# State-space stage of a hybrid decoder step: the wait of GpSimd's B products for VectorE's C products is dropped

### What does this kernel compute?

```python
bbr = fr[..., None] * br - fi[..., None] * bi      # B, complex
bbi = fr[..., None] * bi + fi[..., None] * br
bur = jnp.einsum('blgc,gpc->blgp', ug, bbr)        # u through B
bui = jnp.einsum('blgc,gpc->blgp', ug, bbi)
...
pr, pi_, hr, hi = jax.vmap(scan_one, ...)(a_r, a_i, bur, bui)   # h[t] = a*h[t-1] + bu[t]
...
yc = (jnp.einsum('blgp,gcp->blgc', hr, c_re) - jnp.einsum('blgp,gcp->blgc', hi, c_im))
y = yc.reshape(bt, L, D_MODEL) + d_skip * uf
g = jax.nn.gelu(y)
out = g * jax.nn.sigmoid(g @ w_glu + b_glu)
```

### Which lines change?

One wait of GpSimd goes. For batches 1 to 3 it begins the B products as soon as the Q products of the batch before have been evicted. The products, their buffers and all else stay as they are.

```diff
@@ pool_qb(L, k) @@
             if k == 0:
                 L.need("bbar_ready", 1)
             else:
                 landed(L.e, ("Q", k - 1, 3))
-                L.need("ca_ready", k)
             g = nc.gpsimd
             t = pt.rearrange("p (g s c) -> p g s c", g=4, s=CH)
             for q in parts:
```

### What does the profiler show before the change?

How to read it: one execution, slowest core, us unless ns; L and a number is a source line. 1 busy time by engine, 2 the same in 40 slices (tenths; PEclk the granted TensorE clock), 3 DMA queues, 4 the chain that set the end, 5 groups by cost and what they waited for, 6 DMA issues and landing times.

```text
span 2026.8 us, 35552 instructions
## 1 busy us (share of the span) xinstructions
PE 1864.1 (92%) x15078; PEld 1723.9 (85%) x15078; DVE 1047.6 (52%) x1724; ACT 738.3 (36%) x1193; POOL 165.2 (8%) x212
## 2 busy tenths in 40 slices
PE   6786999879999999999999988877997999999998
PEld 5676999749999999999998976725974999999998
DVE  6999565654434345237887148512564443344422
ACT  5244464332433333125444247401432343333311
POOL 2353000000000000002000100410000000000000
PEclk8998999999999999999999999978988999999999
DMA  7363355441422332221223322894143233223221
GB/s 184 108 104 62 115 167 187 146 146 43 125 83 83 85 110 65 86 71 52 74 73 112 104 80 74 258 236 145 63 156 115 72 103 97 83 83 98 86 86 45
DMA packets 222001, 216.07 MB, mean 107 GB/s; under 512 B 21612, under 2 KB 205240, under 8 KB 219832
## 3 DMA queue, kind: packets, MB, share of 16 engines
q1 hardware_dynamic: 203768, 140.65, 24.3%
q0 software_dynamic: 17120, 70.13, 10.9%
q10 hardware_dynamic: 992, 3.54, 0.5%
HBM read 198.26 MB, written 11.83 MB: 104 GB/s over the span
## 4 chain that ended last, share of the span: by engine, by line
PE 62%; DVE 8%; DMA 4%; ACT 2%; issue 1%; POOL 0%; DVEq 0%; ACTq 0%; SPq 0%; POOLq 0%
PE ps L1763 50%; PE ps L2573 3%; DVE arena L663 2%; PE ps L1493 1%; DMA arena<-in_cache_swa_v_dram 1%; DMA arena<-in_cache_mem_v_dram 1%; DVE arena L2815 1%; DMA ring<-in_cache_swa_v_dram 1%; PE ps L2912 1%; ACT arena L2845 1%; PE ps L2977 1%; DVE ring_r L2492 1%; PE ps L2562 1%; PE ps L2077 1%; PE ps L2514 1%
## 5 line engine op out<-in xcount | busy, mean ns | idle before, releaser
L1763 PE MATMUL ps<-h_ffn_r,w_parts_r 128*128 128x272 f32 x3328 | 557.3, 288 | 1.5 <-DVE w_parts_r L1756 1.5
L1763 PEld LDWEIGHTS ps<-h_ffn_r,w_parts_r 128*128 128x128 f32 x3328 | 469.9, 189 | 2.0 <-DVE w_parts_r L1756 1.9
L1763 PE MATMUL ps<-h_lo_r,w_parts_r 128*128 128x272 f32 x1920 | 379.9, 288 | 0.9 <-DVE act_lo_r L1855 0.9
L1763 PEld LDWEIGHTS ps<-h_lo_r,w_parts_r 128*128 128x128 f32 x1920 | 295.0, 188 | 1.4 <-DVE act_lo_r L1855 1.4
L1750 ACT ACTIVATE w_parts_r<-ring 128x2048 fp32r<-128x2048 f32 (+1 forms) x76 | 128.5, 1691 | 343.0 <-PE ps L1763 343.0
L1871 DVE TENSOR_TENSOR arena<-ps,rstd 128x272 f32<-128x272 f32 (+1 forms) x176 | 69.2, 436 | 286.4 <-PE ps L1763 286.4
L1756 DVE TENSOR_TENSOR w_parts_r<-ring,w_parts_r 128x2048 fp32r<-128x2048 f32 (+1 forms) x76 | 152.9, 2011 | 119.6 <-ACT w_parts_r L1750 118.9
L1763 PE MATMUL ps<-act_lo_r,w_parts_r 128*128 128x272 f32 x704 | 145.2, 288 | 0.0
L641 DVE TENSOR_TENSOR arena<-arena 128x32 f32<-128x32 f32 (+7 forms) x216 | 128.4, 607 | 21.9 <-ACT arena L2172 14.8
L1763 PE MATMUL ps<-h_hi_r,ring_r 128*128 128x272 f32 x640 | 135.1, 293 | 0.0
L663 DVE RECIPROCAL arena<-arena 128x544 f32<-128x544 f32 (+3 forms) x42 | 115.6, 2753 | 12.3 <-ACT arena L2162 7.6
(11 more groups left out here) (434 smaller groups left out, 3528.5 us busy)
## 6 DMA issues: line engine op xcount, KB each, us to landing
ring<-in_ffn_w_in_dram SPq DMA_DIRECT2D x88, 512.0 KB, 5.0
ring<-in_ffn_w_out_dram SPq DMA_DIRECT2D x16, 1408.0 KB, 6.3
ring<-in_attn_w_qkv_dram SPq DMA_DIRECT2D x18, 1024.0 KB, 5.0
arena<-in_cache_mem_k_dram POOLq DMA_DIRECT2D x16, 1024.0 KB, 8.8
arena<-in_cache_mem_v_dram POOLq DMA_DIRECT2D x16, 1024.0 KB, 5.4
ring<-in_mem_w_kv_dram SPq DMA_DIRECT2D x12, 1024.0 KB, 5.8
ring<-in_mem_w_q_dram SPq DMA_DIRECT2D x8, 1024.0 KB, 5.9
ring<-in_mem_w_o_dram SPq DMA_DIRECT2D x8, 1024.0 KB, 5.1
```

Of the source, the lines that this page charges most:

```text
L1763: last = [t.matmul(outs[h], wp[:, k, cs], x[:, half(h)], start=start and n == 0, stop=stop and n == 2) for h in range(2)]
```

### How long did it take before?

| | before |
|---|---|
| time, median of 3 | 2027.8 us |
| time of the profiled execution | 2028.73 us |
| span of the profiled execution | 2026.8 us |
| TensorE busy (share of the span) | 1864.1 us (92%) |
| VectorE busy | 1047.6 us (52%) |
| ScalarE busy | 738.3 us (36%) |
| GpSimd busy | 165.2 us (8%) |

### What did the forecast say?

VectorE bounds the state-space stage; 9.5 us of contention against 7 us relieved, 2.5 us more a batch, 7 us over three, less 2 us of gaps, gives about 5 us more: 2033 us, 8 in 10 between 2025 and 2038 us.

### What happened to the run time?

Run time stayed within half a per cent, up by 0.39%.

| | before | after |
|---|---|---|
| median of 14 runs each | 2028.19 us | 2035.55 us |
| ratio, 95% interval | | 1.0039 [1.0029, 1.0048] |
| span of the profiled execution | 2026.8 us | 2043.7 us |
| first product of the gated unit starts | 217.34 us | 227.32 us |

The account below looks back on a forecast made before the run.

Parts of the forecast that it names:

- The bound: State-space stage: VectorE, almost without gaps from 66 to 200 us, sets the time, not TensorE's 6.16 us wait for GpSimd.
- 9.5 us of loss per batch: Rotations and v_ca: if slowed like v_states, twelve GpSimd products of about 1.6 us overlap for 19 us, costing 9.5 us.
- 7 us of relief: Before the change, about 14 of GpSimd's 18.4 us cost VectorE some 7 us a batch; that cost moves away.
- 7 us net over three: VectorE's contention over three batches: 2.5 us more a batch, 7 us in all.
- the forecast had said for batch 3: Batch 3's GpSimd products start late enough to keep some of the PSUM reads beside them.
- half rate: VectorE beside GpSimd runs at half its rate: six v_states products take 8.81 us, against 4.39 us when GpSimd is done.
- 2 us of VectorE's gaps: Gaps ahead of the tap adds, about 2 us each in batches 1 and 3, close and give back some 2 us.
- The case for a gain: v_ca's broadcast products hardly slow, v_states runs free, tap gaps close: about 2020 us; faster by over 0.2% given 0.14.

### Why was the prediction right?

**The bound.** VectorE works on each of the four batches in turn: it multiplies C by powers of the decay (`v_ca`) and then runs the states over the chunks (`v_states`); the gated unit follows the stage. The forecast took VectorE as what sets the end of the stage, not TensorE's wait for GpSimd's B products, which TensorE turns (Q). That held. The wait of 6.16 us ahead of batch 1's Q products vanished, and still the first product of the gated unit started 10.0 us later in the profiled execution (227.32 against 217.34 us), as VectorE's stage, started 0.3 us later, ended 9.7 us later.

**The main cause.** The kernel became 7.4 us slower (2028.19 to 2035.55 us) because GpSimd's reads of SBUF now fall mostly beside VectorE products whose inputs both lie in SBUF, which they slow, and less beside PSUM reads and gaps, where they cost nothing: 6.8 us net over the stage in the profiled executions. VectorE's longer waits for TensorE add 2.6 us there. Both engines were always going to run at once; the change chose beside which work. Before, the B products of a batch began with VectorE's reads of PSUM, which they do not slow (four products take 1.80 us with B products beside them and without), and ran on beside `v_states` and its gaps. After, most of them run beside the rotations and `v_ca`, whose inputs both lie in SBUF. Over three batches the rotations and `v_ca` lost 25.1 us and `v_states` won back 18.3 us. Two runs show that this is the cause. Four extra B products ahead of each of batches 1 to 3, beside the rotations and `v_ca`, with every wait of the kernel before kept, made it 9.2 us slower (2038.34 against 2029.17 us). And the changed order, with fills that read nothing in place of the B products of batches 1 to 3, was 16.2 us faster than the kernel before (2012.96 us). So the earlier start by itself does no harm; the reads beside `v_ca` do. The fills are also shorter than the products (0.52 us), so that it is the reads rests on `v_ca` running at its free length beside them.

The Trainium skill, in "SBUF — State Buffer", section "Who interferes with whom", says that a VectorE instruction with two SBUF inputs contends with a GpSimd instruction that reads SBUF and not with one that only writes it. The traces agree: the five 128x512 products of `v_ca` for batch 2 took 3.46 us beside fills and 7.98 us beside GpSimd's products.

**The size of it.** The forecast gave 9.5 us of loss per batch against 7 us of relief, 7 us net over three. Measured were 10.3, 7.9 and 6.9 us of loss and 6.1 us of relief a batch on average. The first batch lost more, since its twelve products lie wholly beside SBUF work; the last two less, since their start comes behind that of `v_ca` and their last three or so products reach the PSUM reads, as the forecast had said for batch 3. The net of 6.8 us is the forecast one. That the price came out so close is in part luck: the forecast worked with half rate, while the loss is about 0.86 us for each GpSimd product met (see the last part), nearly the same for twelve products of about 1.6 us.

**The step that failed.** The forecast let 2 us of VectorE's gaps, its waits for TensorE's results, close and so came to 5 us in all. Instead VectorE's gaps grew from 3.9 to 6.5 us, an error of 4.6 us. Those of batch 1 did shrink, from 2.0 to 0.8 us, but batch 0 got 1.7 us of new ones and batch 3 grew from 1.9 to 4.1 us. TensorE's rows point to why: the taps within a chunk (K) need `v_ca`, which now ends late, so that TensorE stood 8.90, 4.53 and 2.67 us ahead of K of batches 0 to 2; and behind K in TensorE's order come the turned outputs, the next inputs, Q and W (the sum that each chunk adds to the state). As `v_states`, undisturbed, took about 14 instead of 20 us, VectorE came round to the next taps and the next W before that chain was through. With fills in place of the B products the gaps were 11.0 us, so this chain is the next bound once VectorE runs free. With the wait dropped for batch 3 alone, the kernel took 2035.30 us, 6.1 us more than the 2029.17 us before; in its profiled execution 3.9 us of the stage's 6.8 us were such waits and 2.9 us contention. The median of 7.4 us lies between the 5 us of the forecast and the 9.4 us that the two profiled executions give for the stage; where those 2 us were won back is not shown.

**The other side.** The case for a gain, about 2020 us, was that `v_ca`, with its broadcast operands, would hardly slow beside GpSimd. It did not come: its 128x512 products went from 0.69 to about 1.6 us.

### What carries over to other kernels?

A wait that protects no data may still be worth its place: it can keep one engine's work off another's worst stretch. Before an off-path engine is let start earlier, look which instructions of the bounding engine it will then run beside, and price the overlap from the same instructions with and without it; here the same six products of `v_states` stood in the trace of the kernel before at 8.81 and 4.39 us. Waits of the bounding engine are not idle time for sale either: while VectorE waited for the taps, GpSimd ran for free. With four more B products ahead of each batch VectorE's 2.0 us of gaps in batch 1 fell to none, and its six products of `v_states` there took 8.82 instead of 7.08 us.

### What was not expected of the hardware?

**The loss is a fixed time per pair, not a rate.** The forecast spoke of half rate. The groups of VectorE's products by shape (busy us, mean ns), in the rotations and `v_ca` of batch 0, first undisturbed in the kernel before:

```profile
L641 DVE TENSOR_TENSOR arena<-arena 128x1024 f32<-128x1024 f32 x6 | 7.2, 1223 | 0.1
...
L641 DVE TENSOR_TENSOR arena<-arena 128x512 f32<-128x512 f32 x5 | 3.4, 689 | 0.1
```

The same beside GpSimd after, in batch 0 and in `v_ca` of batch 1:

```profile
L641 DVE TENSOR_TENSOR arena<-arena 128x1024 f32<-128x1024 f32 x6 | 12.5, 2103 | 0.1
```

```profile
L641 DVE TENSOR_TENSOR arena<-arena 128x512 f32<-128x512 f32 x4 | 6.2, 1546 | 0.1
```

A product of 1024 loses 0.88 us and one of 512 loses 0.86 us: about 0.8 to 0.9 us for each GpSimd product that it meets, whatever its own length. The half rate was a chance of the sizes: a free 128x512 product takes 0.69 us, not much less than what it loses. GpSimd's products meanwhile stretch with the length of VectorE's: 1.10 us beside PSUM reads, about 1.43 us beside 512 and 1.97 us beside 1024, so the two take turns. The Trainium skill, in "SBUF — State Buffer", section "SBUF: two separate sides", says that whichever of the two starts first holds the shared ports for its whole instruction and the other is fully blocked. Here the loss of 0.86 us is less than the 1.10 us that a GpSimd product takes undisturbed, so the block does not cover all of it.

**TensorE's clock.** Three stretches of the kernel after: from and to, length, TensorE busy (matmuls), granted clock as a share of 2.4 GHz, busy share of the DMA engines, GB/s:

```profile
97.00:105.90 8.90, 0.04 (x1) 0.76 0.38 118
106.00:112.40 6.40, 6.40 (x64) 0.54 0.00 0
112.50:119.40 6.90, 6.90 (x34) 1.00 0.66 82
```

After the 8.90 us in which TensorE waited for `v_ca`, K of batch 0 ran almost wholly at the lower of the two levels (0.54 of 2.4 GHz, near 1.2 GHz) and took 6.58 us; in the kernel before, where TensorE had stood 1.79 us, its two halves took 1.92 us each at a granted clock of 1.00:

```profile
95.30:99.40 4.10, 3.83 (x64) 1.00 0.69 231
```

The 2.7 us more are enough to explain the new gap of batch 0, 1.7 us ahead of the tap adds, though no run has taken the clock by itself.
